# Sample group's key scores: queries as a 32-column stationary operand in four column groups, keys streamed, result transposed back

## The diff under test

The query buffer of four sequences (4 x 8 columns) becomes a 32-column stationary operand. Each of four matmuls streams 512 key columns (four pages) through it, each in its own column group of the array, and writes 32 partitions of one PSUM bank; four more do so for 128 window columns each. Three quarters of the rows so made belong to other sequences and are not read. ScalarE copies the result to SBUF, TensorE transposes it in five 128x128 blocks after the compressed keys and values of b-1, and VectorE scales the 8 columns that belong to b into the score buffer, now at the end of its round. Waits on the scores move to where the PSUM banks are used again.

```diff
@@ Sample, buffers
+        QDr = take(NS * 8)
+        QD = QDr.rearrange("p (b h) -> p b h", b=NS)
+        RAW, RAWw = rs[:, 0:512], gst[:, 0:128]
@@ pe, compressed scores (b >= 2) and halves (b == 1)
+                        pe.wait_ge(*at("s_scores", min(b, NS) - 1))
...
+                        if b == 1:
+                            pe.wait_ge(*at("s_scores", 0))
@@ pe, scores
-                        if b >= 1:
-                            pe.wait_ge(*at("s_scores", b - 1))
-                        for pg in range(NPAGE):
-                            ins = nc.tensor.matmul(PS[:, 2, pg * 8:pg * 8 + 8], p_[:, pg, 2, :], QD[:, b, :], start=True, stop=True)
-                        nc.tensor.matmul(PS[0:1, 2, 128:136], KV[:, 2, T + b:T + b + 1], QD[:, b, :], start=True, stop=True)
+                        four = QDr[:, b // 4 * 32:b // 4 * 32 + 32]
+                        for c in range(4):
+                            nc.tensor.matmul(PS[32 * c:32 * c + 32, 2, :], four, p_[:, 4 * c:4 * c + 4, 2, :], start=True, stop=True,
+                                             tile_position=(0, 32 * c))
                         pe.wait_ge(*at("win", b))
+                        if b >= 2:
+                            pe.wait_ge(*at("s_cmp_scores", b - 2))
                         for i in range(4):
-                            nc.tensor.matmul(PS[:, 2, 136 + i * 8:144 + i * 8], WIN[b % 2][:, i * 128:(i + 1) * 128], QD[:, b, :], start=True, stop=True)
-                        ins = nc.tensor.matmul(PS[0:1, 2, 168:176], KV[:, 4, T + b:T + b + 1], QD[:, b, :], start=True, stop=True)
+                            nc.tensor.matmul(PS[32 * i:32 * i + 32, 6, 128:256], four, WIN[b % 2][:, i * 128:(i + 1) * 128], start=True, stop=True,
+                                             tile_position=(0, 32 * i))
+                        nc.tensor.matmul(PS[0:1, 6, 16:24], KV[:, 2, T + b:T + b + 1], QD[:, b, :], start=True, stop=True)
+                        ins = nc.tensor.matmul(PS[0:1, 6, 24:32], KV[:, 4, T + b:T + b + 1], QD[:, b, :], start=True, stop=True)
                         ins.then_inc(*step("pe", "s_sc_ps", b))
@@ pe, after the compressed keys and values of b-1
+                    if b < NS:
+                        pe.wait_ge(*at("s_raw", b))
+                        nc.tensor.transpose(PS[:, 6, 256:384], RAWw, id128)
+                        for k in range(4):
+                            ins = nc.tensor.transpose(PS[:, 2, k * 128:(k + 1) * 128], RAW[:, k * 128:(k + 1) * 128], id128)
+                        ins.then_inc(*step("pe", "s_row_ps", b))
@@ act, end of the round
+                        act.wait_ge(*at("s_sc_ps", b))
...
+                        nc.scalar.copy(RAW, PS[:, 2, :]).then_inc(*step("act"))
+                        nc.scalar.copy(RAWw, PS[:, 6, 128:256]).then_inc(*step("act", "s_raw", b))
@@ dve, from ahead of the product of HID to the end of the round
-                        v.wait_ge(*at("s_sc_ps", b))
-                        nc.vector.tensor_scalar(SC_[:, 0:16, o], PS[:, 2, 0:128].rearrange("p (s h) -> p s h", s=16), SCALE, None, ALU.mult).then_inc(*step("dve"))
...
+                        v.wait_ge(*at("s_row_ps", b))
+                        rows_ = PS[:, 2, :].rearrange("p (k c n) -> p k c n", k=4, c=4)[:, :, :, h:h + 8]
+                        nc.vector.tensor_scalar(SC_[:, 0:16, o].rearrange("p (c k) n -> p k c n", k=4), rows_, SCALE, None, ALU.mult).then_inc(*step("dve"))
...
+                        nc.vector.tensor_scalar(SC_[:, 17:21, o], v3(PS[:, 6, 256:384], 4)[:, :, h:h + 8], SCALE, None, ALU.mult).then_inc(*step("dve"))
```

More of the change, by code:

```diff
@@ L1593, in build @@
         KCs = take(128)
-        QD = take(NS * 8).rearrange("p (b h) -> p b h", b=NS)
+        QDr = take(NS * 8)
+        QD = QDr.rearrange("p (b h) -> p b h", b=NS)
+        RAW, RAWw = rs[:, 0:512], gst[:, 0:128]
         SC_ = take(NSLOT * 64).rearrange("p (s n) -> p s n", s=NSLOT)
@@ L1787, in act @@
                             nc.scalar.activation(HSGs[:, kv * 128:kv * 128 + 127], src, ACT.Sigmoid, bias=PEB[:, kv:kv + 1]).then_inc(*step("act", "s_hid_parts", b - 1))
+                    if b < NS:
+                        act.wait_ge(*at("s_sc_ps", b))
+                        if b >= 1:
+                            act.wait_ge(*at("s_row_ps", b - 1))
+                        else:
+                            act.wait_ge(*at("gate_out", 23))
+                        nc.scalar.copy(RAW, PS[:, 2, :]).then_inc(*step("act"))
+                        nc.scalar.copy(RAWw, PS[:, 6, 128:256]).then_inc(*step("act", "s_raw", b))
                 for br in ("cmp", "sel", "win"):
@@ L1819, in dve @@
                         nc.vector.tensor_scalar(SC_[0:127, 22, c * 8:c * 8 + 8], PS[0:127, 6, 0:8], SCALE, None, ALU.mult).then_inc(*step("dve", "s_cmp_scores", c))
-                    if b < NS:
-                        o = slice(b * 8, b * 8 + 8)
-                        v.wait_ge(*at("s_sc_ps", b))
-                        nc.vector.tensor_scalar(SC_[:, 0:16, o], PS[:, 2, 0:128].rearrange("p (s h) -> p s h", s=16), SCALE, None, ALU.mult).then_inc(*step("dve"))
-                        nc.vector.tensor_scalar(SC_[0:1, 16, o], PS[0:1, 2, 128:136], SCALE, None, ALU.mult).then_inc(*step("dve"))
-                        nc.vector.tensor_scalar(SC_[:, 17:21, o], PS[:, 2, 136:168].rearrange("p (s h) -> p s h", s=4), SCALE, None, ALU.mult).then_inc(*step("dve"))
-                        nc.vector.tensor_scalar(SC_[0:1, 21, o], PS[0:1, 2, 168:176], SCALE, None, ALU.mult).then_inc(*step("dve", "s_scores", b))
                     if 1 <= b <= NS:
@@ L1834, in dve @@
                         nc.vector.tensor_copy(v3(VCs[0:127, c, :], 2), PS[0:127, 4:6, 0:64]).then_inc(*step("dve", "s_kvc", c))
+                    if b < NS:
+                        o = slice(b * 8, b * 8 + 8)
+                        h = b % 4 * 8
+                        v.wait_ge(*at("s_row_ps", b))
+                        rows_ = PS[:, 2, :].rearrange("p (k c n) -> p k c n", k=4, c=4)[:, :, :, h:h + 8]
+                        nc.vector.tensor_scalar(SC_[:, 0:16, o].rearrange("p (c k) n -> p k c n", k=4), rows_, SCALE, None, ALU.mult).then_inc(*step("dve"))
+                        nc.vector.tensor_scalar(SC_[0:1, 16, o], PS[0:1, 6, 16:24], SCALE, None, ALU.mult).then_inc(*step("dve"))
+                        nc.vector.tensor_scalar(SC_[:, 17:21, o], v3(PS[:, 6, 256:384], 4)[:, :, h:h + 8], SCALE, None, ALU.mult).then_inc(*step("dve"))
+                        nc.vector.tensor_scalar(SC_[0:1, 21, o], PS[0:1, 6, 24:32], SCALE, None, ALU.mult).then_inc(*step("dve", "s_scores", b))
                 v.wait_ge(*so_far("dve"))
```

## The computation

```python
def gathered_attend(q, kg, vg, tok, q_pos):
    ...
    s = jnp.einsum('bqgjd,bgqsd->bgjqs', qg, kg).astype(jnp.float32) * A_SCALE
    ...
def band_attend(q, k, v, q_pos, k_pos):
    ...
    s = jnp.einsum('bqgjd,bkgd->bgjqk', qg, k).astype(jnp.float32) * A_SCALE
```

## Baseline

| what | value |
|---|---|
| median of 3 runs | 1803.31 us (1800.86 to 1806.76) |
| profiled execution's span | 1803.9 us |
| PE busy | 1622.2 us (90%) |
| share of PE in the chain that ended last | 86% |
| L1702 in that chain | 2% |
| ScalarE copy of 256 columns from PSUM (L1778) | 0.37 us |
| SyncE's waits for scores before it fetches key pages, 1075 to 1168 us | 34.1 us in 5 waits |

### Profiler output for the unedited kernel

How to read it: one execution, slowest core, us unless ns; L and a number is a source line. 1 busy time by engine, 2 the same in 40 slices (tenths; PEclk the granted TensorE clock), 3 DMA queues, 4 the chain that set the end, 5 groups by cost and what they waited for, 6 DMA issues and landing times.

```text
span 1803.9 us, 26156 instructions
## 1 busy us (share of the span) xinstructions
PE 1622.2 (90%) x10837; PEld 1323.3 (73%) x10837; DVE 747.0 (41%) x1299; ACT 270.6 (15%) x521; POOL 99.9 (6%) x184
## 2 busy tenths in 40 slices
PE   4999899999998997899988799949997999999994
PEld 3887699887766785667654588836786888888883
DVE  3225865335646513334323200040217666456654
ACT  1014201111321002222222100100001000000001
POOL 0000000000000102000000022321100000000000
PEclk9999999999999797889887877859998999999997
DMA  4223210111221348312120155543421221312211
GB/s 150 82 72 94 71 32 16 40 48 45 74 82 35 143 157 128 81 56 78 59 59 18 60 185 173 179 118 92 165 71 70 94 94 70 140 47 71 105 59 48
DMA packets 67929, 156.14 MB, mean 87 GB/s; under 512 B 13425, under 2 KB 32946, under 8 KB 66498
## 3 DMA queue, kind: packets, MB, share of 16 engines
q1 hardware_dynamic: 42194, 97.01, 17.1%
q0 software_dynamic: 16400, 48.43, 9.1%
q10 hardware_dynamic: 9216, 9.02, 1.5%
HBM read 140.52 MB, written 18.04 MB: 88 GB/s over the span
## 4 chain that ended last, share of the span: by engine, by line
PE 86%; DVE 8%; ACT 4%; issue 2%; DMA 1%; ACTq 0%; POOL 0%; DVEq 0%; POOLq 0%
PE PS L2052 23%; PE PS L250 19%; PE PS L240 13%; PE PS L1674 4%; PE PS L1404 3%; PE PS L1429 2%; PE PS L1702 2%; PE PS L1758 2%; PE PS L1425 1%; PE PS L585 1%; PE PS L586 1%; PE PS L573 1%; ACT arena L1457 1%; PE PS L265 1%; PE PS L1420 1%
## 5 line engine op out<-in xcount | busy, mean ns | idle before, releaser
L240 PE MATMUL PS<-xn,ring 128*128 128x260 f32 x1152 | 280.8, 399 | 20.1 <-DVE xn L332 5.8
L2052 PE MATMUL PS<-arena 128*128 128x260 f32 x1208 | 276.9, 384 | 0.0
L240 PEld LDWEIGHTS PS<-xn,ring 128*128 128x128 f32 x1152 | 224.3, 199 | 63.8 <-DVE xn L332 6.6
L2052 PEld LDWEIGHTS PS<-arena 128*128 128x128 f32 x1208 | 230.5, 191 | 35.7
L250 PE MATMUL PS<-xn,ring 128*128 128x260 f32 x928 | 207.3, 386 | 1.5 <-DVEq L259 1.5
L250 PEld LDWEIGHTS PS<-xn,ring 128*128 128x128 f32 x928 | 178.0, 192 | 29.5 <-DVEq L259 1.6
L250 PE MATMUL PS<-arena,ring 128*128 128x260 f32 x512 | 124.0, 406 | 2.2 <-DVE arena L1957 1.6
L250 PEld LDWEIGHTS PS<-arena,ring 128*128 128x128 f32 x512 | 103.6, 204 | 20.1 <-DVE arena L1957 2.0
L1404 PE MATMUL PS<-arena 64*128 64x128 f32 (+3 forms) x128 | 57.0, 605 | 29.7 <-ACT arena L1457 29.1
L2052 PE MATMUL PS<-xn,arena 128*128 128x260 f32 x304 | 74.7, 390 | 8.7 <-DVE xn L2110 8.7
L1674 PE MATMUL PS<-arena 128*128 128x256 f32 x256 | 72.2, 451 | 2.4 <-DVE arena L1814 2.4
(11 more groups left out here) (466 smaller groups left out, 2164.6 us busy)
## 6 DMA issues: line engine op xcount, KB each, us to landing
ring<-in_w SPq DMA_DIRECT2D x73, 512.0 KB, 3.7
ring<-in_w_up SPq DMA_DIRECT2D x28, 512.0 KB, 4.5
arena<-in_pages SPq DMA_DIRECT2D x64, 192.0 KB, 3.6
arena<-in_pages POOLq DMA_DIRECT2D x64, 192.0 KB, 3.9
arena<-in_w_up SPq DMA_DIRECT2D x16, 512.0 KB, 4.4
gate_rows<-gst ACTq DMA_DIRECT2D x24, 260.0 KB, 4.2
arena<-gate_rows POOLq DMA_DIRECT2D x24, 260.0 KB, 3.5
ring<-in_w SPq DMA_DIRECT2D x24, 256.0 KB, 3.0
```

The lines of the kernel that those rows point to most:

```text
L240: ins = nc.tensor.matmul(PS[:, 2 * bank + half, 0:HALF], weight(g, k), XN[:, k, half * HALF:(half + 1) * HALF], start=k == 0, stop=k == KT ...
L2052: ins = nc.tensor.matmul(product_ps(n, x), w[:, k * 128:(k + 1) * 128], src[:, k, :], start=k == 0, stop=k == kts - 1)
```

## Timing with the edit

New time over old: 0.9755, so faster.

The kernel after took 1758.47 us (median of 4, 1757.08 to 1758.92) against 1802.09 us (median of 4): a ratio of 0.9755, 95% interval 0.9737 to 0.9773, or 43.6 us less.

What follows compares the result with a forecast made beforehand. TensorE was taken to bound the score loop. Replacing 7.1 us by 4.0 us saves 3.1 us a round, 25 us in eight, plus 3 us from the clock: 1775 us, range 1755 to 1794 us.

Steps and rivals of the forecast that it cites:

- the overlap: Score streams: column groups overlap, so half of the serial 3.6 us (pages) plus 0.9 us (windows) was taken, 2.3 us.
- the clock: After the scores: denser streams may shorten the stretch at low granted clock, counted at 0.4 us a round, 3 us in all.
- TensorE sets the pace in the loop: Score loop: TensorE is busy for 17.05 us of an 18 us round, with one gap of 0.95 us shown.
- the work behind the loop simply began earlier: After the score loop: softmaxes and value products simply begin earlier; no size given.
- The transposes: Score loop: five transposes add 1.0 us a round, with a fill about 1.3 us.
- ScalarE's copies: Score loop: ScalarE's copy, about 1.1 us, hides behind L1716 and L1719.
- the forecast's 3.1 us a round: Score loop: new streams, new rows and transposes take 4.0 us for 7.1 us, saving 25 us in eight rounds.
- the key fetch: Score loop: key fetches have some 7 us of waiting a round, so they should keep up.
- The feared way to slower: Score streams: no overlap, low level, 9 us for 4.5; round grows 3.6 us, kernel about 1832 us; slower 0.06.

## Looking back

### Why the kernel became faster, and by more than was forecast

The main cause: the scores no longer are 20 small matmuls per sequence (40 records), each of which loads a 128-column block of keys for 8 columns of work. Eight streams took their place, so that TensorE's stretch for the scores shrank from 6.7 to 1.76 us a round, and with the small matmuls went the slow clock that they left behind. With all streams forced into one column group, so that nothing overlaps, the kernel took 1774.45 us, and the stretch from the loop's start to the value products still fell from 186.1 to 158.3 us; letting the four column groups run side by side took it to 142.3 us. So 27.8 us of the 43.9 us come without the overlap and 16.1 us from it. Within the 27.8 us the low clock is the largest part: with the 16 short matmuls over pages computed once more beside the streams, the kernel took 1795.96 us, and the low clock came back and cost 2.0 us a round, 16 us in eight. VectorE's later place in the round, tried alone in the old kernel (1794.64 us), took 6.7 us off that stretch by removing a wait. These two parts come from different kernels, so they need not add up with the rest.

The forecast was 1775 us, with a range of 1755 to 1794 us, so the 1758.47 us lie near its fast end, and partly by luck: the overlap and the clock were both worth more than was counted, and waits for key pages gave 6.1 us back. Without that give-back the sum would have come to about 1752 us, outside the range.

Point by point:

- That TensorE sets the pace in the loop, and that shortening the scores shortens the round one for one, held: rounds of 17.9 us became 11.65 us, and the work behind the loop simply began earlier.
- The overlap was taken as half of the serial time, 2.3 us for page and window streams, after matmuls that alternate between two groups. With four groups it was nearly complete: the 8 records over pages started over 0.88 us, against 3.45 us in one group. With the scores of the new rows and a 0.41 us wait the whole stretch took 1.76 us. The Trainium skill, "TensorEngine Tiling (Array Packing)", section "Performance Considerations", lists this kind of change, for a moving operand of 32 columns: swap the operands and use 4x column tiling. Here, with the 32 query columns of four sequences, four groups ran 3.9 times as fast as one. The Trainium skill, on the same page, section "Key Properties", says that different tiles can load weights and multiply in parallel, which the 3.45 to 0.88 us agree with.
- The transposes were counted at 1.3 us and took 0.9 us up to the next hidden rows. ScalarE's copies (0.58 and 0.27 us) hid behind the compressed products, as said, but for the first round, which has none: there TensorE waited 0.84 us. Together with the overlap, the forecast's 3.1 us a round was 4.0 us for the same work: 6.7 us less 1.76 us less 0.9 us. (The forecast had 7.1 us for the 6.7 us, as it read one round and not the mean.)
- The step that failed most was the clock. It was counted at 0.4 us a round, since transposes and small products would remain. They did remain, and the granted clock was 1.00 through them and through the hidden rows of all rounds but the first and the last: that is 0.5 us in the compressed products and 1.7 us in the hidden rows, 2.2 us a round. What had brought the fall was the short matmuls: with 16 of them back it returned, and with only VectorE's wait removed from the old kernel it stayed. Which trait of them does it, the weight loads or the few columns, no run here separates.
- That the key fetch has enough slack failed in part. Some 7 us of waiting a round were counted, but the rounds became 6.3 us shorter. The DMA share went from about 0.6 to about 0.9, the hidden rows of one round waited 0.9 us for pages, those of the last 2.2 us, after which the low clock cost them 3 us more. This give-back, about 6 us, kept 50 us from being reached. In the last round the last page landed at 1118.5 us, 0.1 us before the hidden rows began. It took 6.1 us to land, where the median for the pages that GpSimd fetched was 4.0 us; SyncE had begun to fetch weights just before, at 1112.25 us, but that this slowed the page is not shown. With all streams in one column group, where rounds took 14.2 us, the last wait was 0.3 us.

The feared way to slower, streams that neither overlap nor run at 2.4 GHz, did not come: even with all streams in one column group a record of 512 columns took 0.43 us, at a granted clock of 1.00.

### What to carry to other kernels

Where a matmul has a wide stationary operand and few moving columns, look at the weight loads: here they were busy for 3.65 of the 3.67 us of 16 such matmuls. Making the narrow side stationary and the wide side move paid here, even with a copy and transposes to turn the result back; the copy fitted behind other work, and the transposes cost 0.9 us a round. Read the granted clock by stretch, not only the busy share: a stretch of short matmuls was 100% busy here and still handed a slow clock to the long ones behind it. After such a gain look at once at what feeds the loop: here the waits for page transfers, which had slack before, and the low clock behind one of them cost 6.1 us of the gain.

### What was not expected of the hardware

In the old kernel with VectorE's scaling moved to the end of its round, PE had no gap in the round shown, and the granted clock still went from 1.00 in the page scores (32 records at 117 ns) to 0.50 in the window scores, the compressed products and the first hidden rows. Four 32-column groups streaming 512 float32 columns each took 0.88 us from the first start to the start of the window records, against 3.45 us in one group: next to a quarter of 3.45 us, 0.86 us, four streams read at once lost 0.02 us.
